# Mixer A's stores of the prompt's cache: from SyncE's queue to Pool's, one per value unit

**Trace summary.** How to read it: one execution, slowest core, us unless ns; L and a number is a source line. 1 busy time by engine, 2 the same in 40 slices (tenths; PEclk the granted TensorE clock), 3 DMA queues, 4 the chain that set the end, 5 groups by cost and what they waited for, 6 DMA issues and landing times.

```text
span 2160.0 us, 44441 instructions; the slowest of 8 cores (2131.9 to 2160.0 us)
## 1 busy us (share of the span) xinstructions
PE 1755.3 (81%) x14352; PEld 1081.0 (50%) x14352; DVE 1303.3 (60%) x2014; ACT 1187.1 (55%) x2190; POOL 502.8 (23%) x592
## 2 busy tenths in 40 slices
PE   3676776888698858988489887777777999999997
PEld 1454554555465636665266664444433445444443
DVE  3454465556365645665357566788775677777763
ACT  3544465677376845877468685888777111111110
POOL 1032201414114122141232312333233011111111
PEclk9798988999799989999799998999998999999999
DMA  7499655599578995798947896899855488877656
GB/s 184 131 213 233 160 167 139 154 197 178 152 183 175 193 199 152 179 178 171 200 138 198 170 197 162 164 175 176 164 166 164 137 218 232 222 219 195 202 165 176
DMA packets 135007, 387.67 MB, mean 179 GB/s; under 512 B 15600, under 2 KB 87808, under 8 KB 130912
## 3 DMA queue, kind: packets, MB, share of 16 engines
q10 hardware_dynamic: 5680, 178.06, 35.3%
q1 hardware_dynamic: 97024, 119.95, 20.4%
q0 software_dynamic: 32080, 86.82, 19.3%
HBM read 360.08 MB, written 230.06 MB: 273 GB/s over the span
## 4 chain that ended last, share of the span: by engine, by line
PE 55%; ACT 12%; issue 11%; DVE 9%; DMA 8%; another core or an unknown queue 2%; SPq 1%; ACTq 1%; POOL 1%; DVEq 0%; POOLq 0%
PE ps L1179 18%; PE ps L1291 10%; PE ps L1176 7%; PE ps L1310 5%; DMA scr_ab<-ra 5%; PE ps L1238 4%; PE ps L1323 4%; PE ps L1218 3%; PE ps L1190 2%; ACT expt L1445 2%; ACT nl L1426 2%; DVE pt L1624 2%; ACT nl L1430 1%; ACT sq L1397 1%
## 5 line engine op out<-in xcount | busy, mean ns | idle before, releaser
L1179 PE MATMUL ps<-xT,rw 128*128 128x512 bf16 x2368 | 626.3, 399 | 68.9 <-DMA xT<-scr_x 57.2
L1624 DVE TENSOR_TENSOR pt<-expt,mask 128x512 bf16<-128x512 f32 x512 | 398.3, 794 | 208.6 <-ACT expt L1445 193.3
L1179 PEld LDWEIGHTS ps<-xT,rw 128*128 128x128 bf16 x2368 | 233.7, 104 | 312.6 <-issue 120.1
L1445 ACT ACTIVATE expt<-ps 128x512 f32<-128x512 f32 x512 | 297.5, 602 | 51.8 <-PE ps L1218 35.8
L1426 ACT ACTIVATE nl<-ps,epsS 128x512 f32<-128x512 f32 x257 | 176.2, 686 | 176.0 <-PE ps L1190 169.8
L1397 ACT ACTIVATE sq<-ps 128x512 bf16<-128x512 f32 x257 | 151.4, 589 | 203.2 <-PE ps L1179 202.3
L1176 PE MATMUL ps<-rw,xT 128*128 128x128 bf16 x3328 | 222.3, 225 | 20.4 <-issue 12.0
L1176 PEld LDWEIGHTS ps<-rw,xT 128*128 128x128 bf16 x3328 | 210.1, 120 | 29.7 <-issue 23.4
L1238 PE MATMUL ps<-pt,rd 128*128 128x128 bf16 (+1 forms) x1280 | 181.2, 272 | 43.7 <-DVE tt L1637 27.3
L1840 POOL COPY ra<-sq 64x512 bf16<-64x512 bf16 x64 | 65.5, 1023 | 594.7 <-DVE sq L1584 503.8
L1218 PE MATMUL ps<-ra,rd 128*128 128x128 bf16 (+1 forms) x1280 | 152.2, 236 | 25.4 <-ACT expt L1445 12.4
(11 more groups left out here) (174 smaller groups left out, 2573.7 us busy)
## 6 DMA issues: line engine op xcount, KB each, us to landing
xT<-scr_x SPq DMA_DIRECT2D x40, 1024.0 KB, 12.7
sa<-ca ACTq DMA_DIRECT2D x32, 1020.0 KB, 10.1
ra<-ca POOLq DMA_DIRECT2D x48, 512.0 KB, 7.3
rw<-win POOLq DMA_DIRECT2D x72, 256.0 KB, 14.1
rb<-x SPq DMA_DIRECT2D x32, 512.0 KB, 6.5
rb<-xh SPq DMA_DIRECT2D x16, 512.0 KB, 8.3
scr_x<-xT POOLq DMA_DIRECT2D x8, 1024.0 KB, 10.1
scr_ab<-ra SPq DMA_DIRECT2D x64, 128.0 KB, 5.9
```

The costliest lines, as they stand in the source:

```text
L1179: ins = pe.matmul(bank[:, 0:u.ncols], lhsT=wt[:, n, :], rhs=rhs, start=(n == 0), stop=(n == 7))
L1445: act.activation(out=EXPT[u.t % 3][:, :], in_=PS[3 + u.st][:, :], func=AF.Exp, scale=0.125).then_inc(s_exp, 1)
L1624: dve.tensor_tensor(out=PT[u.t % 4][:, :].rearrange("p (a c) -> p a c", c=256), in0=EXPT[u.t % 3][:, :].rearrange("p (a c) -> p a c", c=25 ...
```

**Starting point.**

- time before, median of 3 runs: 2174.66 us (2168.29 to 2180.97)
- the profiled execution's own time: 2161.61 us
- its span, slowest core (core 1): 2160.0 us (all cores 2131.9 to 2160.0)
- PE, DVE, ACT, POOL busy: 81%, 60%, 55%, 23%
- `pa<-rb` from SyncE's queue: x88 of 64 KB, 14.2 us to landing; x20 of 256 KB, 14.6 us
- `xT<-scr_x` from SyncE's queue: x40 of 1024 KB, 12.7 us to landing
- DMA engines, mean moved: 179 GB/s

**Computes.**

```python
def layer_prompt(x, norm_gain, w_in, qk_norm_a, qk_norm_b, b_sinks, w_branch_a, w_branch_b, w_out):
    a_qkv, (bq, bk, bv), gates = project_inputs(x, norm_gain, w_in, qk_norm_a, qk_norm_b)  # h = rms_norm(x); h @ w_in
    s_len = x.shape[1]
    o_list, lse_list, new_a = [], [], []
    for g in range(A_GROUPS):             # windows 128, 512, 2048; dilations 1, 4, 16
        q, k, v = a_qkv[g]
        o, lse = dilated_prompt(q, k, v, A_WINDOWS[g], A_DILATIONS[g])
        o_list.append(o)
        lse_list.append(lse)
        keep = min(A_WINDOWS[g], s_len)
        new_a.append(jnp.stack([k[:, s_len - keep:], v[:, s_len - keep:]], axis=2))
    o_b, _ = banded_attention(bq, bk, bv, alibi_slopes(B_HEADS, 1), b_sinks, B_WINDOW, 1)
    keep = min(B_WINDOW, s_len)
    new_b = jnp.stack([bk[:, s_len - keep:], bv[:, s_len - keep:]], axis=2)
    y = merge_branches(x, jnp.stack(o_list), jnp.stack(lse_list), o_b, gates, w_branch_a, w_branch_b, w_out)
    return y, new_a, new_b
```

**Change tried.** Mixer A's key stores and value stores are issued by Pool. A value unit's stores become one of up to 4 x 128 rows in place of up to four of 128 rows; Pool issues it two computing units after the unit that made the values. Mixer B's two stores stay with SyncE. The bytes are the same.

```diff
-                vo1 = [pa_d[0][:, 512 + 128 * c:640 + 128 * c] if i == 3 else None for i in range(4)] if tail else None
+                vo1 = (3, 1, pa_d[0][:, 512 + 128 * c:640 + 128 * c].unsqueeze(1)) if tail else None
...
-                                 vout=[v2[i] for i in range(4)] if tail else None))
+                                 vout=(0, 4, v2) if tail else None))
...
-                                    vout=[v3[r0 + i] for i in range(4)] if last else None)))
+                                    vout=(0, 4, v3[:, r0:r0 + 4, :]) if last else None)))
...
-                    vo_use[u.vi] += sum(x is not None for x in u.vout)
+                    vo_use[u.vi] += 1
...
+    def kout_rows(u):
+        dst_d, row0, nblk, col0 = u.kout
+        return dst_d[row0:row0 + 128 * nblk, col0:col0 + 128].rearrange("(b p) c -> p b c", p=128)
...
     def gpsimd_program(pool):
+        n_post, v_waiting = 0, []
+
+        def v_rows(u):
+            first, n, dst = u.vout
+            q.wait_ge(s_vo, u.vo + 1)
+            pool.dma_start(out=dst, in_=VO[u.vi][:, 128 * first:128 * (first + n)].rearrange("p (r c) -> p r c", c=128)).then_inc(d_vo[u.vi], 16)
...
         for what, u, n in order:
+            if what == "post" and u.npe:
+                n_post += 1
+                while v_waiting and v_waiting[0][0] <= n_post:
+                    v_rows(v_waiting.pop(0)[1])
+                if u.kind == "v" and u.vout is not None and u.ck[0] != "b":
+                    v_waiting.append((n_post + 2, u))
...
+            elif what == "kout" and u.ck[0] != "b":
+                q.wait_ge(s_ko, u.ko + 1)
+                pool.dma_start(out=kout_rows(u), in_=KO[u.ki][:, 0:128 * u.kout[2]].rearrange("p (b c) -> p b c", c=128)).then_inc(d_ko[u.ki], 16)
...
     def sync_program(sp):
-            elif what == "kout":
-                dst_d, row0, nblk, col0 = u.kout
-                dv = dst_d[row0:row0 + 128 * nblk, col0:col0 + 128].rearrange("(b p) c -> p b c", p=128)
+            elif what == "kout" and u.ck[0] == "b":
                 q.wait_ge(s_ko, u.ko + 1)
-                if u.ck[0] == "b":
-                    sp.dma_start(out=dv, in_=BKO[:, :].rearrange("p (b c) -> p b c", c=128)).then_inc(d_bo[0], 16)
-                else:
-                    sp.dma_start(out=dv, in_=KO[u.ki][:, 0:128 * nblk].rearrange("p (b c) -> p b c", c=128)).then_inc(d_ko[u.ki], 16)
-            elif what == "post" and u.kind == "v" and u.vout is not None:
+                sp.dma_start(out=kout_rows(u), in_=BKO[:, :].rearrange("p (b c) -> p b c", c=128)).then_inc(d_bo[0], 16)
+            elif what == "post" and u.kind == "v" and u.vout is not None and u.ck[0] == "b":
                 q.wait_ge(s_vo, u.vo + 1)
-                for i, dap in enumerate(u.vout):
-                    if dap is None:
-                        continue
-                    if u.ck[0] == "b":
-                        sp.dma_start(out=dap, in_=BVO[:, :]).then_inc(d_bo[1], 16)
-                    else:
-                        sp.dma_start(out=dap, in_=VO[u.vi][:, 128 * i:128 * i + 128]).then_inc(d_vo[u.vi], 16)
+                sp.dma_start(out=u.vout[2], in_=BVO[:, :]).then_inc(d_bo[1], 16)
```

More of the change, by code:

```diff
@@ L657, in window_units @@
                       knorm((k, CH_K(2, c)), xfill[w], "x", 3, [(ALL, K2S[cu].ap[:, :])], slots=[K2S[cu]], kout=(pa_d[1], 0, 4, 128 * c) if tail else None)]
-                vo1 = [pa_d[0][:, 512 + 128 * c:640 + 128 * c] if i == 3 else None for i in range(4)] if tail else None
+                vo1 = (3, 1, pa_d[0][:, 512 + 128 * c:640 + 128 * c].unsqueeze(1)) if tail else None
                 us.append(v_unit((k, CH_V(1, c)), [xfill[w]], "x", [(512 * w + 128 * b, 1) for b in range(4)], [("pair", V1S[cu], 0)], [V1S[cu]], 4, vout=vo1))
-                v2 = pa_d[1][:, 512 + 128 * c:640 + 128 * c].rearrange("(i r) c -> r i c", r=4)
+                v2 = pa_d[1][:, 512 + 128 * c:640 + 128 * c].rearrange("(i r) c -> i r c", r=4)
                 us.append(v_unit((k, CH_V(2, c)), [xfill[w]], "x", [(512 * w + r, 4) for r in range(4)], [("pair", V2S[cu], 0)], [V2S[cu]], 4,
-                                 vout=[v2[i] for i in range(4)] if tail else None))
+                                 vout=(0, 4, v2) if tail else None))
                 uq1 = norm_unit((k, CH_Q(1, c)), xfill[w], "x", 0, [(H0, QR[q1][H0, 0, :]), (H1, QR[q1][H1, 1, :])], q_tile=qr_tile[q1])
@@ L688, in build_program @@
                 place([f(3) for f in (k3_unit, q3_unit)])
-            v3 = pa_d[2][:, 512 + 128 * c:640 + 128 * c].rearrange("(i r) c -> r i c", r=16)
+            v3 = pa_d[2][:, 512 + 128 * c:640 + 128 * c].rearrange("(i r) c -> i r c", r=16)
             for r0 in range(0, 16, 4):
                 M.append(job(v_unit((k, CH_V(3, c)), xfill, "x", [(r, 16) for r in range(r0, r0 + 4)], [("pair", vc3, r0)], [vc3], 16,
-                                    vout=[v3[r0 + i] for i in range(4)] if last else None)))
+                                    vout=(0, 4, v3[:, r0:r0 + 4, :]) if last else None)))
             after = len(M) + 1
@@ L758, in build_program @@
         M.append(job(v_unit((k, CH_BV), [xfill[w]], "x", [(512 * w + 128 * b, 1) for b in range(4)], [("kv", vs[0], 0, 0), ("kv", vs[1], 0, 1)], list(vs), 4,
-                            vout=[pb_d[:, 128:256] if i == 3 else None for i in range(4)] if tail else None)))
+                            vout=(3, 1, pb_d[:, 128:256]) if tail else None)))
         for c in range(4):
```

**Effect.** Change in run time: +0.56%.

The changed kernel is slower by half a per cent: the ratio of its time to that of the kernel before is 1.0056, with a 95% interval of 1.0033 to 1.0080. The lowest times are 2178.36 us after and 2168.29 us before; the medians over all 20 runs of each, 2200.56 and 2177.33 us, include executions in which one die ran at a lower granted clock, which the ratio leaves out. All further ratios are against the kernel before, run on the same chip.

A forecast was written before the change was run, and what follows sets the result against it. TensorE was taken to be held by waits for `xT` behind stores in SyncE's queue: 2174.7 us, less 57.2 us of waits, plus 10 us left in place, gives about 2127 us, with a range of 2106 to 2158 us.

The forecast's parts named there:

- Where TensorE waits: Last superblock of each pair of heads, mixer A: TensorE waits 57.2 us in three waits for `xT`, held by nothing else.
- That loads freed from the stores in SyncE's queue would land sooner and end these waits: At those waits: with the stores out of SyncE's queue, loads of `xT` and halo pass them; 57.2 us come off.
- The 10 us left in place: In the three waits for `xT`: 10 us kept as an estimate, since loads still share full DMA engines with stores and copies.
- The low end of the range, 2106 us: Whole kernel: the fastest time in the forecast range of 2106 to 2158 us around 2127 us.
- Pool's queue filling up: Strongest way to slower: Pool stands 31 us in each of four pairs, delaying query copies; about 2242 us; slower had chance 0.06.
- Charging nothing for them: Pool's 48 store issues, 0.55 us each or 26 us in all, add no time, as Pool is busy 23%.

**Why the prediction was wrong.**

The forecast was 2127 us, 2.2% faster; the kernel became 0.56% slower.

**Where TensorE waits: right in the main.** It was read that TensorE stands still for 57.2 us in three waits for a window of `xT`, one at each change from a pair of heads to the next. All cores had them, 58.1 us in the mean. That nothing else holds TensorE there was too strong: from 400 to 1330 us its other waits added up to 103 us more, in pieces of 5 us and less for the most part.

**That loads freed from the stores in SyncE's queue would land sooner and end these waits: wrong, and this is the step that failed.** The prediction took the issue of one store, which stood for 31.33 us in SyncE's queue, as what held a load that TensorE waited for until 1073.8 us, and expected loads to pass once the stores were in another queue. That load had been issued at 1018.25 us, ahead of this store, and all stores ahead of it had landed by 1013.6 us. With the stores gone from that queue the mean wait was 62.4 us, and issues of plain loads stood for up to 11.64 us in it on the core that was read. In part the queue did hold loads: 9 of the 27 waits of all cores (some 17 of the 58.1 us in the mean) ended with a load issued only 6 to 12 us before it landed; on core 2 one was issued at 554.0 us, behind issues that had stood for 15.77, 6.51 and 3.69 us. After the change none of 34 waits was of this kind. The load of the same window was issued 32 us sooner on core 2, landed only 6 us sooner, and TensorE waited 15.0 us for it in place of 11.7 us. Freeing the issue moved the delay into the transfer.

The main cause of the measured outcome is that the DMA engines are full at the changes from one pair of heads to the next, mainly with the bulk copies of the sample caches from ScalarE's queue, which the change does not touch. In the third of the stalls (1047 to 1065 us, core 1) the copies had 61.8% of the engines, Pool's queue 24.2% and SyncE's queue, with the loads, 8.8%. With the copies of these stretches left out, and the stores where they had been, the mean wait for `xT` fell from 58.1 to 2.6 us and the time to 0.9653 of the kernel before; with the same copies left out of the changed kernel it was 0.9663. The queue that the stores are issued from made no difference that these intervals can tell, with or without room in the engines.

The Trainium skill says it in DMA: Bandwidth & Descriptors, section "Issuing engines are not separate DMA queues": DMAs "will ultimately run on the same 16 DMA engines and interleave with each other", whichever engine started them, and a second issuing engine saves only issue time. This case agrees: 62.4 us of waits against 58.1 us. The same page, section "Queues, rings and completion order", has each DMA engine take turns between its queues by packets. In that stall 61.8% for a queue whose large packets have some 62 KB, beside 8.8% for one whose packets mostly have 1 KB, points that way; but its counts of 80 and 206 packets are not one for one, and no run here changed the size of the copies' packets, so it is not shown.

**The 10 us left in place: mis-sized.** The prediction named the full engines (a DMA share of 0.98 in the stall), and then left 10 us of the waits as an estimate that no row carried. It measured 62.4 us. The row with the share of 0.98 was the answer, and it was used as a footnote. Even with each store cut to one partition of 128, which takes nearly all of the stores' bytes away and which no move to another queue can do, 41.7 us stayed. The low end of the range, 2106 us, had no term at all: with every one of these waits gone the sum gives 2174.7 - 57.2, or 2117.5 us.

**Pool's queue filling up: named as the danger, did not come.** No store's issue on Pool took over 0.83 us. The 48 issues and the waits for their data (40.3 us of Pool's idle time on core 0) did not turn into a wait of TensorE for Pool that the profile names. Charging nothing for them is not shown right by that, as the next paragraph says.

**Why half a per cent slower, and not equal: not settled.** By the start of mixer B the cores are 14.7 us behind in the mean, of 20.4 us at the end. Up to there TensorE's waits grew by 12.0 us (299.3 to 311.3): 4.3 us for `xT`, and 6.6 us that the profile gives to nothing it shows; behind it, 5.1 us were added in waits for ScalarE's squares. The 4.3 us are no more than two executions differ by: a kernel with the same change and the same packets, its copies only written in more pieces, took 1.0053 (1.0026 to 1.0081) and waited 57.2 us. The unexplained waits follow the queue: from 400 to 1330 us they were 18.6 us before and 18.3 us with the stores merged in SyncE's queue, 25.6 us with the change and 24.4 us with the copies in more pieces. That the stores now share Pool's queue with the weights would fit, but is only argued. Merging the stores alone gave 1.0023 (0.9997 to 1.0048), and the whole change 1.0056 (1.0033 to 1.0080); the intervals overlap, so neither half is shown to be the cause.

**What to carry to other kernels.**

When a transfer is late, look at the DMA share of that stretch and at which queue holds it before the order of the queue that issued it. Where the share was near 1, moving transfers between queues was worth nothing here, and fewer bytes there were worth 3.5%. Room elsewhere has to be measured: moving these copies out of the three stalls cost 2.3% on top of the change (1.0285 against 1.0056 of the kernel before). A long issue tells that the queue does not drain, not why: it stood at stores before and at loads after. And read for each wait when its load was issued and when it landed, since the late ones here were of two kinds, held before the issue or long in flight.

**What the runs showed of the hardware.**

- Cutting a contiguous copy into four times as many pieces left its packets as they were: 5680 packets and 178.06 MB in the queue of the copies with either.
- The same stores went in fewer and larger packets from Pool's queue, and not by being merged: packets under 2 KB were 87808 before, 86848 with the stores merged in SyncE's queue, and 65344 with the merged stores in Pool's, at the same 387.67 MB to within 0.01. The kernel's time did not gain from it.
- 39.3 MB less of background copying, a tenth of a core's 387.67 MB, was worth 3.5% of the time of a kernel whose TensorE is busy 81% of the span, about 1.9 us for each MB. The stores, 11 MB, were worth about 1%, or 2 us for each MB.
